# Four more slots for the attention cache in the place of the input x

**Profiler page.** The page is one execution under the profiler, slowest core; times in us unless marked ns, Lnnn a source line. Parts: engine busy times, 40 slices in busy tenths (PEclk is TensorE's granted clock), DMA queues, the critical chain, the costliest instruction groups (busy, mean ns, idle before and its releaser), DMA issues.

```text
span 2168.1 us, 36717 instructions
## 1 busy us (share of the span) xinstructions
PE 2102.4 (97%) x14918; PEld 1886.7 (87%) x14918; DVE 1648.4 (76%) x2663; ACT 920.5 (42%) x1100; POOL 330.4 (15%) x292
## 2 busy tenths in 40 slices
PE   6999999899999999999999999999999999999996
PEld 2888888688799999999998999889999999899996
DVE  3576999544566999788878888787888888876686
ACT  3343333633532248444434434444344444444444
POOL 0000001200000046011222222223222222210000
PEclk9999999999999999999999999999999999999998
DMA  9978885988744465798899899998899999988853
GB/s 400 386 279 309 307 301 196 394 328 320 312 172 147 152 232 210 272 338 309 332 375 354 334 383 369 361 369 357 361 371 367 373 362 380 361 325 305 298 199 122
DMA packets 113329, 673.39 MB, mean 311 GB/s; under 512 B 12336, under 2 KB 13744, under 8 KB 50320
## 3 DMA queue, kind: packets, MB, share of 16 engines
q1 hardware_dynamic: 77184, 444.63, 53.9%
q0 software_dynamic: 33648, 219.49, 25.9%
q10 hardware_dynamic: 2336, 6.98, 0.8%
HBM read 649.10 MB, written 21.95 MB: 310 GB/s over the span
## 4 chain that ended last, share of the span: by engine, by line
PE 86%; DVE 7%; DMA 4%; ACT 1%; issue 1%; POOL 0%; SPq 0%; DVEq 0%; ACTq 0%
PE vb L1775 18%; PE vb L1760 15%; PE vb L1777 7%; PE vb L1762 6%; PE zb L606 5%; PE zb L608 5%; PE zb L607 5%; PE vb L1812 3%; PE vb L1349 2%; PE vb L1726 2%; PE zb L590 2%; PE zb L1800 2%; PE zb L592 1%; PE zb L591 1%; PE zb L1702 1%; DVE lo L531 1%
## 5 line engine op out<-in xcount | busy, mean ns | idle before, releaser
L526 ACT ACTIVATE hi<-raw_two 128x1024 fp32r<-128x1024 f32 x624 | 652.0, 1057 | 874.3 <-PE zb L608 211.4
L531 DVE TENSOR_TENSOR lo<-raw_two,hi 128x1024 fp32r<-128x1024 f32 x624 | 760.0, 1223 | 330.5 <-ACT hi L526 327.9
L1760 PE MATMUL vb<-act_hl,hi 128*128 128x416 f32 x1728 | 524.1, 369 | 0.7 <-DVE lo L531 0.7
L1775 PE MATMUL vb<-w_rest,hi 128*128 128x416 f32 x1440 | 465.1, 367 | 0.0
L1762 PE MATMUL vb<-act_hl,lo 128*128 128x208 f32 x1620 | 419.9, 259 | 0.0
L1760 PEld LDWEIGHTS vb<-act_hl,hi 128*128 128x128 f32 x1728 | 318.6, 188 | 24.0 <-issue 19.5
L1777 PE MATMUL vb<-w_rest,lo 128*128 128x208 f32 x1200 | 310.1, 258 | 0.0
L1762 PEld LDWEIGHTS vb<-act_hl,lo 128*128 128x128 f32 x1620 | 309.1, 191 | 0.2
L1775 PEld LDWEIGHTS vb<-w_rest,hi 128*128 128x128 f32 x1440 | 270.8, 188 | 1.5
L606 PE MATMUL zb<-act_hl,hi 128*128 128x288 f32 x768 | 230.6, 300 | 0.0
L784 POOL DMA_INDIRECT ug<-in_u_rows,idx x80 | 124.1, 1551 | 698.0 <-DVE hid_s L2459 667.0
(11 more groups left out here) (325 smaller groups left out, 2941.4 us busy)
## 6 DMA issues: line engine op xcount, KB each, us to landing
raw_two<-in_v SPq DMA_DIRECT2D x128, 1024.0 KB, 8.2
raw_two<-in_u SPq DMA_DIRECT2D x112, 1024.0 KB, 8.3
raw_two<-in_w_in SPq DMA_DIRECT2D x40, 1024.0 KB, 6.0
ada_first<-in_w_ada SPq DMA_DIRECT2D x64, 512.0 KB, 9.4
ada_mid<-in_w_ada SPq DMA_DIRECT2D x64, 512.0 KB, 6.2
ada_late<-in_w_ada SPq DMA_DIRECT2D x64, 512.0 KB, 7.5
raw_two<-in_w_out SPq DMA_DIRECT2D x16, 1024.0 KB, 6.4
raw_two<-in_w_q SPq DMA_DIRECT2D x16, 1024.0 KB, 5.0
```

The lines of the kernel that those rows point to most:

```text
L526: act.activation(hi[s][:, :], raw[4 * (q % 2) + s], ACT.Copy).then_inc(hi_ready, 1)
L531: dve.tensor_tensor(lo[4 * (q % 2) + s][:, :], raw[4 * (q % 2) + s], hi[s][:, :].bitcast(F32), ALU.subtract) \
L1760: last = pe.matmul(out[:, 0:2 * ND], w_h, act_hl[:, k, :, 0:ND], start=(k == 0), stop=(k == KC - 1))
L1775: last = pe.matmul(out[:, 0:2 * ND], v_h, w[:, e % 2, :, :], start=(e == 0), stop=(e == GI - 1))
```

**Old kernel.**

- Median of 3 runs (lowest to highest): 2174.03 us (2169.22 to 2175.57)
- Profiled execution: its own time, its span: 2169.87 us, 2168.1 us
- TensorE matmul busy (PE): 2102.4 us, 97% of the span
- VectorE busy (DVE): 1648.4 us, 76%
- ScalarE busy (ACT): 920.5 us, 42%
- GpSimd busy (POOL): 330.4 us, 15%
- DMA, mean over the span: 311 GB/s

**Reference program.**

```
h = rmsnorm(x) * (1 + mods[1]) + mods[0]          # mods = silu(c) @ w_ada + b_ada, 6 x 2048 columns
z = h @ w_in                                      # a, gate (1024 each), q, k, v (8 heads of 128 each)
conv = swish(layernorm(dwconv31(a * sigmoid(gate))))
attn = dilated window attention, 8 heads; the samples attend
       to cache_k, cache_v (8 samples, 256 positions, 8 heads, 128)
x = x + (1 + mods[2]) * (concat(conv, rmsnorm(attn)) @ w_out)     # the first residual
h = rmsnorm(x) * (1 + mods[4]) + mods[3]
x = x + (1 + mods[5]) * peer(h)                   # product-key retrieval over 16384 experts
y = rmsnorm(x)
```

**Patch.** Slots 16 to 19 are added in the memory of `xT`. The first four cache loads go there and are issued behind the store of the convolution history, once the first norm has read `xT`. The other loads are given other slots, the waits of the output weights and late modulation weights follow, and `xT` is loaded again after the 24th cache tile is used, on the same queue behind the last cache load. The first residual waits for it.

```diff
-CACHE_SLOT = list(range(16)) + [0, 1, 2, 3, 4, 5, 6, 7, 12, 13, 14, 15, 10, 11, 2, 3]
+CACHE_SLOT = [16, 17, 18, 19, 4, 5, 6, 7, 8, 9, 10, 11, 0, 1, 2, 3, 12, 13, 14, 15, 16, 17, 18, 19, 14, 15, 0, 1, 10, 11, 2, 3]
...
-                (16512 + 16384, 16512 + 16384, act_hi_at + 9216 - 32768, zone - 49152)[s // 4] + 4096 * s
-                + (10240 if s // 2 == 5 else 0)) for s in range(16)]
+                (16512 + 16384, 16512 + 16384, act_hi_at + 9216 - 32768, zone - 49152, x_at - 65536)[s // 4] + 4096 * s
+                + (10240 if s // 2 == 5 else 0)) for s in range(20)]
...
             if isinstance(q, int) and q == Q_OUT + 1:
-                sp.wait_ge(cache_used, (18, 32)[two])
+                sp.wait_ge(cache_used, (28, 32)[two])
...
             if q == Q_OUT:
-                act.wait_ge(cache_used, 21 + s)
+                act.wait_ge(cache_used, 5 + s)
...
                     elif k < 6:
-                        sp.wait_ge(cache_used, 28)
+                        sp.wait_ge(cache_used, 18 if k < 4 else 26)
...
-                if n >= 16:
+                if n >= 20:
                     last_in_slot = max(m for m in range(n) if CACHE_SLOT[m] == CACHE_SLOT[n])
                     pool.wait_ge(cache_used, last_in_slot + 1)
...
+            pool.wait_ge(h_ready, 4)
+            for n in range(4):
+                load_cache(n)
             pool.wait_ge(ada_used, 8 * ADA_BEFORE)
...
             pool.wait_ge(unit_used, 4 * Q_OUT + 4)
-            for n in range(12):
+            for n in range(4, 16):
                 load_cache(n)
...
-            for n in range(12, 20):
+            for n in range(16, 20):
                 load_cache(n)
...
             for n in range(20, 32):
                 load_cache(n)
+            pool.wait_ge(cache_used, 24)
+            pool.dma_start(xT[:, :, :], xT_d).then_inc(x_back, 16)
...
+            dve.wait_ge(x_back, 16)
             residual(0, 0, 4 * (Q_OUT + 1) + 6)
```

More of the change, by code:

```diff
@@ L357, in layer_kernel @@
         x_in = sem("x_in")
+        x_back = sem("x_back")
         glu0_in = sem("glu0_in")
```

**Outcome.** About level: a run takes 0.36% more time than it did.

The kernel after the change takes 2179.21 us in the median of 10 runs (2174.84 to 2184.48), against 2171.68 us (2165.95 to 2175.94) for the kernel before, in 10 runs. The ratio is 1.0036, with a 95% interval of 1.0026 to 1.0046: 0.36% slower. The profiled execution took 2180.68 us and has a span of 2178.9 us, 10.8 us more than that of before (2168.1). The medians differ by 7.5 us only, so times read from these two profiles somewhat overstate the loss.

A forecast was written before the change was run, and what follows sets the result against it. TensorE, busy for 97% of the span, was taken as the bound, so only its transfer waits count. 4 us more at 190 us and 1 to 2 less at 380 to 425 made about 2 us slower: 2176 us, range 2169 to 2182.

The forecast's parts named there:

- the case it thought likeliest: Whole kernel: time within 0.3% of the kernel before, chance 0.70; slower by over 0.3% had 0.18, faster 0.12.
- another course: Early cache loads delay modulation weights by all 5 us, x reload delays second output weight quad 3 to 4 us: 2182 us.
- the reload of x: 2.36 MB, 5.8 us of transfer, at a DMA share of 0.87, ending some 20 us before the first residual: counted nothing.
- The three terms: Sample attention wait of 2.36 us gone; 1 to 2 us given back at last values; 3 to 5 us new waiting near 190 us.
- 1 to 2 us of the 2.4 to be given back there: Second value product, about 424 to 427 us: last eight cache loads start late, returning 1 to 2 us of the gain.
- wait for the first keys: Sample attention behind the QKV projections: TensorE's 2.36 us wait before its first score product goes with four tiles loaded early.
- The four early loads: Issued about 185 us into full DMA engines, 2.1 MB or 5.0 us of transfer: 3 to 5 us of new TensorE waiting.

**Why the prediction was right about the direction and short in the sum.**

The prediction said 2176 us, about 2 us slower, most likely within 0.3%; the change is 7.5 us slower, 0.36%. The time lies in its range, but the sum fell short by 5.5 us, and the case it thought likeliest (0.70 for within 0.3%) is not the one that came (0.18). That 2179.21 us lies so near to 2176 is in part luck: the forecast was counted from 2174.03 us, the median of three runs, and the kernel before takes 2171.68 us in ten. The upper end of the range, 2182 us, stood for another course, in which the reload of x delays the output weights; that did not happen.

**The main cause: the slots of the last eight cache loads.** The change gives the first two of these loads slots that TensorE frees only while it works on the scores of the second half of the heads. The other six stand behind them in GpSimd's queue, though their slots are free by then. So all eight start at 419.8 us, where six started at 410.3 before, and TensorE waits 6.3 us for them. With another order of those eight slots, and the waits that follow from it, the wait is gone and the ratio to the kernel before falls from 1.0036 to 1.0002: 7.4 us of the 7.8 that the ratio 1.0036 stands for. With the four cache loads that the change issues early, at 185 us, put off to 354 us as well, the same order is worth 8.9 us.

**The three terms, measured.** The change with both mended, the four loads put off and the eight slots reordered, takes 3.0 us less than the kernel before (ratio 0.9986). Putting the four loads back at 185 us adds 3.5 us, and the slots of the change add 7.4 us. The prediction had 2.4 us gained, 3 to 5 us for the early loads, and 1 to 2 us for the late ones. The first two fit; the third is the error. Its sum also slipped: 2.4 us less the 1 to 2 given back leaves 0.4 to 1.4 us gained, where it took off 1 to 2, so its own terms give about 3 us slower and not 2.

**The step that failed: "1 to 2 us of the 2.4 to be given back there".** This term, of the gain from the vanished wait for the first keys, was mis-sized: the late start cost 7.4 us by the ratios, more than the whole gain. The prediction saw the eight loads start late, but priced them too low. It took their 4.2 MB over a bandwidth of 407 GB/s, 10.3 us, and asked only whether the second of the two value products would wait. From the first issue to the last landing it was 16.2 us, and both products waited, 3.00 and 3.35 us. The first four tiles alone took 9.2 us (419.81 to 429.02), with the other four, issued within 3.6 us of the first, in flight beside them. Three things were left out:

- The transfers had run dry when the loads were released: 16 GB/s from 416 to 420 us and 243 from 420 to 424. Against 407 GB/s the second of these stretches is 0.7 MB short; that is 1.6 us, an estimate.
- From 416 to 436 us the windows add up to 4 us x (16 + 243 + 406 + 419 + 457 GB/s) = 6.2 MB, 2.0 MB more than the values; at 407 GB/s that is 4.8 us, an estimate. With the 10.3 and the 1.6 it makes 16.7 us, close to the 16.2 measured. Four late modulation weights of 512 KB each, issued from 427.9 us on, are the likely rest; no run moved them, so their share is argued and not shown. The reload of x is not what delayed the values: with it issued after them all, they landed just as late, 16.2 us after the first issue, and TensorE waited 6.2 us.
- While TensorE waited, its granted clock fell from 1.00 to 0.50 (2.4 to 1.2 GHz), and the two value products took 3.64 us each; before they took 5.37 us together, so that is another 1.9 us. From the last value product to the first residual the kernel then took 32.3 us at a mean granted clock of 0.88, against 30.2 us at 0.94 before.

**The wait for the first keys, before the first score product.** That it would go was right: 2.36 us fell to 0.49. That this gain is worth something was also right: with the four loads put off and the last eight reordered, the kernel is 0.14% faster than before (ratio 0.9976 to 0.9996). In the change it was lost at the value products.

**The four early loads.** The prediction had them collide with the modulation weights in a stretch in which the DMA engines are full, for 3 to 5 us. They do: the weight load on the chain takes 15.2 to 16.1 us in the three profiles with the loads at 185 us, and 12.5 to 13.5 us in the three without them there. TensorE's waits for modulation weights grow from 1.2 us in the kernel before to 3.8 in the change, and with the loads put off to 354 us they are 0.6. By the ratios the collision costs 2 us (1.0036 to 1.0027) or, with the last slots reordered, 3.5 us (1.0002 to 0.9986). The intervals are wide for such a difference; the exact cost stays open. The Trainium skill states in "DMA: Bandwidth & Descriptors", section "Issuing engines are not separate DMA queues", that transfers started by different engines run on the same 16 DMA engines and interleave. The traces agree: with loads that GpSimd issued in flight, a load that SyncE issued took 16.10 us in the change, 2.65 us longer than before it.

**The reload of x.** It was counted as nothing, and it costs nothing measurable. Issued only after the last cache tile is used, at 437 us, it leaves the ratio at 1.0039, and the first residual still waits for TensorE.

**What to carry to other kernels.**

When buffers are given new slots, go through the loads in the order in which their queue issues them and ask what frees each slot: one late slot held up six loads behind it here, so the latest-freed slots belong to the last loads. A load that is merely moved off one wait needs a place where the transfers are slack. Here, with the last slots reordered, moving four loads from a full stretch (417 GB/s) to a nearly empty one (66 GB/s in the kernel before) took the ratio from 1.0002 to 0.9986. And price a late burst from its issue to its last landing, with what else will be in flight, and add what TensorE's clock loses while it waits.

**What the runs showed of the hardware.**

Short waits in a row can cost more than their length. In the change, with four cache loads issued at 185 us, three waits of TensorE for modulation weights (0.94, 1.40 and 1.50 us, with about 1 us of products between them) were followed by about 6 us at a granted clock of 0.50. So the QKV products ended 5.6 us late, although the waiting had grown by only 2.7. That does not come every time. Below are the windows from 200 to 205 us of three profiles with the same early loads: the change, the change with x reloaded late, and the change with the last slots reordered. The columns are the stretch and its length, busy us of TensorE, its weight loads, VectorE, ScalarE and GpSimd, then granted clock, DMA share and GB/s.

```profile
200.00:205.00 5.00, 3.50 (x11) 1.05 (x8) 0.00 (x0) 0.68 (x2) 0.00 (x0) 0.68 1.03 422
```

```profile
200.00:205.00 5.00, 4.01 (x15) 2.52 (x16) 0.92 (x3) 1.14 (x2) 0.00 (x0) 0.66 1.02 419
```

```profile
200.00:205.00 5.00, 3.49 (x24) 2.60 (x23) 0.99 (x3) 1.14 (x2) 0.00 (x0) 1.00 1.02 418
```

The granted clock is 0.68, 0.66 and 1.00, the waits for modulation weights sum to 3.8, 2.9 and 3.3 us, and the QKV products end at 379.2, 376.6 and 375.6 us. With the same loads and much the same waits that end moved by up to 3.6 us between executions, so one profile is not enough to price such a stall. The Trainium skill, in "TensorE: Matmul & The Clock Gate", section "What's actually happening", states that the clock takes one of two levels, 1.2 or 2.4 GHz; the change agrees: in windows of 1 us from 198 to 210 us its granted clock is 0.50 or 1.00 in all but the two in which it changes.
